# Compressed-branch pages loaded as quarters and turned by VectorE in a paged sparse-attention decoder step

**Profiler page.** The page is one execution under the profiler, slowest core; times in us unless marked ns, Lnnn a source line. Parts: engine busy times, 40 slices in busy tenths (PEclk is TensorE's granted clock), DMA queues, the critical chain, the costliest instruction groups (busy, mean ns, idle before and its releaser), DMA issues. The chain is left out here.

```text
span 2075.2 us, 26135 instructions
## 1 busy us (share of the span) xinstructions
PE 1912.7 (92%) x9695; PEld 1154.3 (56%) x9695; DVE 712.8 (34%) x1620; ACT 473.6 (23%) x1032; POOL 227.0 (11%) x333
## 2 busy tenths in 40 slices
PE   5779999999999999997989999789889999999878
PEld 3345645564655565456864448655555555555467
DVE  3213232323242423240121314167652444444332
ACT  1311211211131112110011011246442333333310
POOL 0000100010001000100000000024352112111000
PEclk8879999999999999998999999779899999999989
DMA  9942561355135422635121236500024444443431
GB/s 299 387 155 72 201 215 43 120 180 187 43 143 183 162 80 106 229 116 219 41 81 41 81 59 245 169 26 2 1 79 186 177 179 173 182 178 123 138 88 43
DMA packets 119388, 281.79 MB, mean 136 GB/s; under 512 B 33320, under 2 KB 41966, under 8 KB 115543
## 3 DMA queue, kind: packets, MB, share of 16 engines
q1 hardware_dynamic: 101100, 170.57, 24.7%
q0 software_dynamic: 12928, 109.54, 13.2%
q10 hardware_dynamic: 5268, 0.36, 0.3%
HBM read 227.79 MB, written 60.86 MB: 139 GB/s over the span
## 5 line engine op out<-in xcount | busy, mean ns | idle before, releaser
L2187 PE MATMUL sample_bank<-area 128*128 128x508 f32 x512 | 234.3, 600 | 4.8 <-DVE area L2428 4.8
L1080 DVE SCALAR_TENSOR_TENSOR mlstm_cring<-mlstm_cring,mlstm_cur_old,mlstm_bank 128x512 f32<-128x512 f32 x128 | 87.1, 743 | 223.4 <-PE mlstm_bank L842 223.4
L2187 PEld LDWEIGHTS sample_bank<-area 128*128 128x128 f32 x512 | 92.0, 190 | 106.6 <-issue 98.7
L1368 PE MATMUL proj_bank<-stage,area 128*128 128x512 f32 x320 | 142.4, 603 | 6.3 <-ACT area L1445 6.3
L760 PE MATMUL mlstm_bank<-h,stage 128*128 128x272 f32 x512 | 126.7, 411 | 15.4 <-issue 10.9
L760 PEld LDWEIGHTS mlstm_bank<-h,stage 128*128 128x128 f32 x512 | 102.0, 200 | 39.3 <-issue 12.6
L815 PE MATMUL mlstm_bank<-h,stage 128*128 128x272 f32 x512 | 121.2, 395 | 0.0
L826 PE MATMUL mlstm_bank<-stage,h 128*128 128x512 f32 x256 | 114.1, 599 | 0.0
L815 PEld LDWEIGHTS mlstm_bank<-h,stage 128*128 128x128 f32 x512 | 96.0, 190 | 27.9 <-issue 9.1
L777 PE MATMUL mlstm_bank<-stage,h 128*128 128x512 f32 x256 | 110.9, 594 | 0.0
L1368 PEld LDWEIGHTS proj_bank<-stage,area 128*128 128x128 f32 x320 | 60.9, 193 | 87.5 <-issue 85.9
(11 more groups left out here) (513 smaller groups left out, 2709.1 us busy)
## 6 DMA issues: line engine op xcount, KB each, us to landing
stage<-in_a_w_in SPq DMA_DIRECT2D x16, 2048.0 KB, 8.9
mlstm_cring<-in_state_C SPq DMA_DIRECT2D x32, 1024.0 KB, 5.5
o_Cs<-mlstm_cring POOLq DMA_DIRECT2D x32, 1024.0 KB, 4.7
stage<-in_a_ada_w SPq DMA_DIRECT2D x4, 2048.0 KB, 12.6
sample_winr<-in_cache_kv_win SPq DMA_DIRECT2D x8, 1024.0 KB, 5.3
o_win_s<-in_cache_kv_win SPq DMA_DIRECT2D x1, 8128.0 KB
stage<-in_w_kv SPq DMA_DIRECT2D x3, 2048.0 KB, 7.7
act_scratch<-mlstm_szt POOLq DMA_DIRECT2D x4, 1088.0 KB, 8.3
```

What stands on the lines that cost most here:

```text
L1080: dve.scalar_tensor_tensor(c, c, cur_old[:, n:n + 1], bank[:, b_big("outer", n * KH + k), :], ALU.mult, ALU.add).then_inc(E["c_new"], 1)
L1368: last = pe.matmul(o, h[:, k, a * P:(a + 1) * P], w[:, k, :], start=(k == 0), stop=(k == KD - 1))
L2187: t = pe.matmul(out, S.w1[:, c, o * 8 + k, :], xt[:, k, :, o:o + M - 1], start=(k == 0 and o == 0), stop=(k == 7 and o == 1))
```

**Timings so far.**

- median of 3 runs: 2077.66 us
- span of the profiled execution: 2075.2 us
- TensorE busy: 1912.7 us (92%)
- VectorE busy: 712.8 us (34%)
- ScalarE busy: 473.6 us (23%)
- GpSimd busy: 227.0 us (11%)
- sample phase, 1555 to 1953 us: TensorE busy: 393.1 of 398 us, granted clock 1.00
- the same stretch: VectorE, ScalarE, GpSimd busy: 162.2, 129.3, 72.7 us

**Reference program.**

```python
def compress(rows, cmp_w1, cmp_b1, cmp_w2, knorm_g):
    L = rows.shape[0]
    M = L // CMP_STRIDE
    sub = rows[:M * CMP_STRIDE].reshape(M, CMP_STRIDE, 2, B_KV_HEADS, B_HEAD_DIM)
    first = jnp.einsum('mpchd,cpde->mche', sub, cmp_w1[:, :CMP_STRIDE])
    second = jnp.einsum('mpchd,cpde->mche', sub, cmp_w1[:, CMP_STRIDE:])
    hid = jax.nn.silu(first[:-1] + second[1:] + cmp_b1[None, :, None, :])
    out = jnp.einsum('mche,ced->mchd', hid, cmp_w2)
    end = jnp.arange(M - 1, dtype=jnp.int32) * CMP_STRIDE + (CMP_LEN - 1)
    return rope(rmsnorm(out[:, 0], knorm_g), end), out[:, 1]
...
            def cmp_sample(n):
                rows = jnp.concatenate([cache_kv_cmp[page_table[n]].reshape(row_shape),
                                        cmp_s[n].astype(cache_kv_cmp.dtype)], axis=0)
                return compress(rows, *cw)
```

**Change tried.** Each partition now holds one quarter (4 tokens, 8 KB) of a block, in four groups of 32 partitions, with four blocks side by side in the free dimension, loaded by four indirect DMAs. VectorE turns one head of 128x1024 elements by one transpose in 32x32 squares, straight into `xt`; keys and values have an `xt` each. `pieces`, the copies of GpSimd, the transposes on TensorE and the copies out of PSUM are gone. The rows of `w1` are loaded in an order that fits the new partitions. In the loop VectorE turns two value heads of sequence n+1 at the start, two ahead of the selection, and the key heads of sequence n+2 two and two around the last sums. The prompt's compression goes the same way with 128x256 elements. The page table is loaded into a second index tile for the quarters by 32 more small DMAs.

```diff
-            for ch in range(2 * BKV):
-                sp.dma_start(rows[:, ch, :].rearrange("m (p d) -> m p d", d=BD), src[:, :, ch, :]).then_inc(E["rows_in"], 16)
+            for q in range(4):
+                sp.dma_start(S.stage[q * 32:(q + 1) * 32, 0:4 * 2 * BKV * BD], src[q]).then_inc(E["rows_in"], 16)
...
+def turn_blocks(dve, out, rows):
+    return dve.transpose(out.rearrange("p k (b i) -> p b k i", i=32), rows)
...
+def load_quarters(pool, I, blk, name, out, loaded):
+    src = I[name].rearrange("g (m q t) c h d -> (g m q) (t c h d)", q=4, t=4)
+    n = 4 * 2 * BKV * BD
+    for b in range(4):
+        pool.indirect_dma_start(out[:, b * n:(b + 1) * n], None, src,
+                                bass.IndirectOffsetOnAxis(ap=blk[:, b:b + 1], axis=0)).then_inc(loaded, 16)
...
             for c in range(2):
-                sp.dma_start(S.w1[:, c], I["cmp_w1"][c].rearrange("(k q) d e -> (q d) k e", q=2)).then_inc(E["w_in"], 16)
+                w1 = I["cmp_w1"][c].rearrange("(s q t) (a j) e -> s q j (t a) e", s=2, q=4, a=2)
+                for s in range(2):
+                    for q in range(4):
+                        sp.dma_start(S.w1[q * 32:(q + 1) * 32, c, s * 8:(s + 1) * 8, :], w1[s, q]).then_inc(E["w_in"], 16)
...
+            quarters = I["page_table"].rearrange("n (b i) -> i n b", i=4)
+            for q in range(4):
+                for m in range(PAGE // CST):
+                    sp.dma_start(S.quarters[q * 32 + m:(q + 1) * 32:PAGE // CST, :, :], quarters,
+                                 allow_slow_non_contiguous=True).then_inc(E["page_in"], 16)
...
-            def copy_pieces(seg, m, before):
...
             def next_rows(m):
-                pool.tensor_copy(S.blk[:, :], S.blocks[:, bass.ds(m, 1)])
+                hold(pool, E["xt_ok"], m * (2 * BKV), E["pass_pool"])
+                pool.tensor_copy(S.blk[:, :], S.quarters[:, bass.ds(m, 1), :].rearrange("p o b -> p (o b)"))
                 pool.drain()
-                load_blocks(pool, I, S.blk, "cache_kv_cmp", S.stage[:, :], E["rows_in"])
+                load_quarters(pool, I, S.blk, "cache_kv_cmp", S.stage[:, :], E["rows_in"])
...
-            def turn_pieces(seg, m, c):
...
-            def products(seg, c, ks):
+            def products(m, c, ks):
                 if ks[0] == 0:
-                    pe.wait_ge(E["out_a"], seg.out_a(6 if c == 0 else 25))
-                    pe.wait_ge(E["out_d"], seg.out_d(7 if c == 0 else 26))
+                    pe.wait_ge(E["xt_ok"], m * (2 * BKV) + (c + 1) * BKV)
...
+                pe.wait_ge(E["hid_ok"], n * 2 + 1)
+                fill_in(0, [0, 1])
                 pe.wait_ge(E["hid_ok"], n * 2 + 2)
...
-                if with_next:
-                    turn_pieces(seg, n + 1, 1)
                 pe.wait_ge(E["top_in"], n + 1)
...
+            def turn_rows(m, c, heads, before=None):
+                if before is not None:
+                    dve.wait_ge(E["hid_mm"], before)
+                if c == 0 and heads[0] == 0:
+                    dve.wait_ge(E["rows_in"], m * 64)
+                for h in heads:
+                    turn_blocks(dve, xts[c][:, :, h, :], rows[:, :, :, c * BKV + h, :]).then_inc(E["xt_ok"], 1)
...
                 dve.drain().then_inc(E["qz_ok"], 1)
+                if after:
+                    turn_rows(n + 1, 1, (0, 1), n * 2 + 2)
                 dve.wait_ge(E["out_mm"], n + 1)
...
+                keys_out(seg, 8)
+                keys_out(seg, 10)
+                if after:
+                    turn_rows(n + 1, 1, (2, 3))
                 dve.wait_ge(E["group_mm"], n + 1)
...
                 dve.tensor_tensor(acc[0:R, 0], acc[0:R, 0], bc(coef[0:R, 0, :], 2, BD), ALU.mult)
+                if after > 1:
+                    turn_rows(n + 2, 0, (0, 1), n * 2 + 3)
                 dve.wait_ge(E["pv_mm"], n + 1)
...
+                if after > 1:
+                    turn_rows(n + 2, 0, (2, 3))
```

More of the change, by code:

```diff
@@ L1549, in _, with compress_pe @@
                 dve.drain().then_inc(E["q_done"], 1)
-def compress_pe(pe, E, it, M, piece, xt, hid, w1, w2, kcv, bank, ident, weights_in=0, between=None):
+def turn_blocks(dve, out, rows):
+    return dve.transpose(out.rearrange("p k (b i) -> p b k i", i=32), rows)
+def compress_pe(pe, E, M, xt, hid, w1, w2, bank, weights_in):
+    n = BKV * (M - 1)
     for c in range(2):
[L1556 to L1570, removed]
+        pe.wait_ge(E["xt_ok"], 4 * c + 4)
         if c == 1:
-            pe.wait_ge(E["hid_ok"], it * 2 + 1)
-        if weights_in and c == 0:
+            pe.wait_ge(E["hid_ok"], 1)
+        else:
             pe.wait_ge(E["w_in"], weights_in)
-        n = BKV * (M - 1)
         for k in range(8):
@@ L1578, in compress_pe @@
                 last = pe.matmul(bank[:, 3, 0:n].rearrange("p (h m) -> p h m", h=BKV), w1[:, c, s * 8 + k, :],
-                                 xt[:, k, :, s:s + M - 1], start=(k == 0 and s == 0), stop=(k == 7 and s == 1))
+                                 xt[:, c, k, :, s:s + M - 1], start=(k == 0 and s == 0), stop=(k == 7 and s == 1))
         last.then_inc(E["hid_mm"], 1)
-    if between:
-        between(2)
-    pe.wait_ge(E["hid_ok"], it * 2 + 2)
+    pe.wait_ge(E["hid_ok"], 2)
     for c in range(2):
@@ L1588, in compress_pe, with compress_act, compress_dve @@
     last.then_inc(E["out_mm"], 1)
-def compress_act(act, E, it, M, xt, hid, b1, ss, bank, eps, between=None):
+def compress_act(act, E, M, hid, b1, ss, bank, eps):
     for c in range(2):
[L1593 to L1601, removed]
+        act.wait_ge(E["hid_mm"], c + 1)
         act.activation(hid[:, c, :, :], bank[:, 3, 0:BKV * (M - 1)].rearrange("p (h m) -> p h m", h=BKV), ACT.Silu,
                        bias=b1[:, c:c + 1]).then_inc(E["hid_ok"], 1)
[L1604 to L1607, removed]
+    act.wait_ge(E["kc_sum"], 1)
     act.activation(ss[0:M - 1, 0:BKV], ss[0:M - 1, 0:BKV], ACT.Sqrt, scale=1.0 / BD, bias=eps[0:M - 1, 0:1]).then_inc(
         E["kc_root"], 1)
-def compress_dve(dve, E, it, M, xt, kcv, ss, tmp, g, C, bank, between=None, last_piece=None):
+def compress_dve(dve, E, M, rows, xt, kcv, ss, tmp, g, C, bank):
     for c in range(2):
[L1614 to L1629, removed]
+        for h in range(BKV):
+            turn_blocks(dve, xt[:, c, :, h, :], rows[:, :, :, c * BKV + h, :]).then_inc(E["xt_ok"], 1)
+    dve.wait_ge(E["out_mm"], 1)
     dve.tensor_copy(kcv[0:M - 1, :], bank[0:M - 1, 4, :])
@@ L1652, in phase_prompt @@
         M = TP // CST
-        rows = S.stage[0:M, :].rearrange("m (c n) -> m c n", c=2 * BKV)
-        n_xt, n_hid = 8 * BKV * M, 2 * BKV * (M - 1)
+        rows = S.stage[:, 0:4 * 2 * BKV * BD].rearrange("p (b t c d) -> p b t c d", b=1, t=4, c=2 * BKV)
+        n_xt, n_hid = 0, 2 * BKV * (M - 1)
         scr = sb("scr", [P, n_xt + n_hid + 4 * BD + P])
-        xt = scr[:, 0:n_xt].rearrange("p (k h m) -> p k h m", k=8, h=BKV)
+        xt = S.spare[:, 0:2 * 8 * BKV * M].rearrange("p (c k h m) -> p c k h m", c=2, k=8, h=BKV)
         hid = scr[:, n_xt:n_xt + n_hid].rearrange("p (c h m) -> p c h m", c=2, h=BKV)
@@ L1755, in _ @@
             pe.transpose(bank[:, 5, 0:2], b1r[:, :], ident[0:2, 0:2]).then_inc(E["b1_tr"], 1)
-            compress_pe(pe, E, 0, M, lambda c, h: rows[:, c * BKV + h, :], xt, hid, S.w1, S.w2, kcv, bank, ident, 80)
+            compress_pe(pe, E, M, xt, hid, S.w1, S.w2, bank, 16 * 19)
             def turn_compressed():
@@ L1889, in _ @@
         def _(dve):
-            compress_dve(dve, E, 0, M, xt, kcv, ss, tmp, S.kg0, C, bank)
+            compress_dve(dve, E, M, rows, xt, kcv, ss, tmp, S.kg0, C, bank)
             dve.wait_ge(E["vcr_zero"], 1)
@@ L1978, in _, with __init__ @@
                     copy_out(u - 3)
-FILLS_ON_ACT = (0, 2, 4, 6, 8, 9, 11, 13, 15, 17, 19, 21, 23, 25, 27, 29)
+KEYS = range(0, 11)
+FILLS = 14
+FILLS_ON_ACT = (0, 1, 3, 5, 7, 9, 11, 13)
 class Fills:
-    def __init__(self, fills, turned, out_a, out_d):
-        self.fills, self.base = fills, (turned, out_a, out_d)
+    def __init__(self, n):
+        self.n = n
     def turned(self, j):
-        return self.base[0] + len([f for f in self.fills if f <= j])
+        return self.n * FILLS + j + 1
     def out_a(self, j):
-        return self.base[1] + len([f for f in self.fills if f <= j and f in FILLS_ON_ACT])
+        return self.n * len(FILLS_ON_ACT) + len([f for f in FILLS_ON_ACT if f <= j])
     def out_d(self, j):
-        return self.base[2] + len([f for f in self.fills if f <= j and f not in FILLS_ON_ACT])
+        return self.n * (FILLS - len(FILLS_ON_ACT)) + len([f for f in range(FILLS) if f <= j and f not in FILLS_ON_ACT])
 def phase_sample(nc, I, S):
@@ L2010, in phase_sample @@
         HW = WIN // 2
-        rows = S.stage[:, :].rearrange("p (a c) -> p a c", a=CST)
-        pieces = sb("pieces", [P, BKV, CST * BD])
+        rows = S.stage[:, :].rearrange("p (b t c d) -> p b t c d", b=4, t=4, c=2 * BKV)
         sel = sb("sel", [P, NPG, KV2])
         winr = sb("winr", [P, TT, KV2])
```

(173 more changed lines are left out.)

80 lines of the change are left out of this document (37 added, 43 removed).

**After the run.** Change in run time: -2.3%.

The changed kernel takes 2030.91 us (median; 2030.32 to 2032.65) against 2077.68 us, a ratio of 0.9773 with a 95% interval of 0.9759 to 0.9787: faster by 46.8 us. The profiled execution spans 2029.7 us where the one before spanned 2075.2 us, 45.5 us less.

The account below looks back on a forecast made before the run. The prediction took TensorE to bound the sample loop. About 38 us from seven turns plus 12 us in the first sequence, less 2 us in the prompt phase, made 48 us saved: 2030 us, range 2010 to 2056 us.

Parts of the forecast that it names:

- The main cause: Sample loop: TensorE, busy 393.1 of 398 us, bounds it; two transpose batches of about 4 us each leave every turn.
- The price of turning one head on VectorE: Added VectorE work in the sample loop: about 1.2 us for each 128x1024 transpose, estimated from a reduction.
- A wait of about 2 us a loop turn for the selected pages: Sample loop: 17 us are left for a load of 14.5 us plus its start, so TensorE waits some 2 us.
- The loop's term: Sample loop: 5 to 6 us off each of seven turns, about 38 us in all.
- The circle of the compressed pages: Sample loop: value heads turned, 13.3 us load, four key heads turned, products; 43 us, close to TensorE's 44 us.
- The first sequence: Start of the sample phase: about 12 us gained, as GpSimd's copies and two transpose batches ahead of the products go.
- The prompt phase: Before the sample phase: about 2 us lost to more small loads of weights.
- The danger named: Sample loop: a VectorE transpose takes about 3.5 us, the page circle grows to 57 us; about 2100 us; slower: chance 0.05.

**Why the prediction came out near the time, and where its terms were off.**

The forecast was 2030 us (2010 to 2056) and 2030.9 us was measured. The main cause it named is the measured one: TensorE bounds the loop over the sample sequences, and the change takes two batches of 32 transposes out of each of its seven turns. A loop turn went from 52.38 us (the forecast read 52.05, from a row that starts within its batch) to 44.76 us, and the loop gave 53.1 us. With two such batches a turn put back on TensorE, and nothing else of the old way, the loop lost 48.9 of the 53.1 us again, and the kernel took 2078.7 us against 2079.0 us before, ratio 1.000 (0.9988 to 1.0013). The missing 4 us fit the batches, which took 3.66 us where the old ones took 3.98. With VectorE's transposes cut to a quarter the kernel stayed at 2031.0 us, so the work moved to VectorE was hidden.

The terms of the sum:

- The price of turning one head on VectorE, taken as 1.2 us from a reduction over 1056 elements at 1253 ns: right, 1219 ns for 128x1024. The Trainium skill, "Vector Engine (DVE) Microarchitecture Reference", section 3.8, says that the transpose mode is pipelined to one element per cycle and lane; the trace agrees in so far as both rows come to 1.19 ns per element and lane.
- A wait of about 2 us a loop turn for the selected pages, which brought the gain of a turn down to 5 to 6 us: wrong. GpSimd's gather starts 0.8 us behind the last product with values, runs for 0.96 us, and the pages land 14.4 us after the issue, 16.2 us in all at most; 17.9 us lie between that product's end and the use, and no turn of the loop shows a wait for these pages. A load of 14.5 us in a gap of 17 us leaves 2.5 us for its start before any wait, so this step did not follow even from its own numbers. The loop's term, 38 us, should have been the two batches themselves: it measured 53.1 us, 7.6 a turn.
- The circle of the compressed pages (value heads turned, next pages gathered, key heads turned, products), put at 43 us beside 44 us of TensorE: right in its total. The last key head is ready 1.4 us ahead of its use in a loop turn of 44.8 us, so the circle takes 43.4 us. The load in it was put at 13.3 us; the pages come 15.4 us after they are asked for. With every transpose on VectorE done twice, a loop turn took 53.4 us and the kernel 2085.6 us, 0.35% (0.19 to 0.50%) more than the kernel before.
- The first sequence, where copies and two batches of transposes stood ahead of the products, put at 12 us: it gave 7.0 us. The estimate left out that TensorE stands for 7.2 us until VectorE has turned the first four heads, and that the first 32 products behind that wait take 15.86 us where they took 13.86 us, at a granted clock of 0.88 instead of 1.00.
- The prompt phase, put at 2 us for the loads of weights: it lost 10.8 us. Of these, 1.8 us lie ahead of the attention. The loads of weights cost what was forecast: counted from the first product of the prompt's compression, TensorE could go on with the weights after 12.4 us where it was 10.3 us. The products behind them took 1.0 us less, as a batch of transposes is gone there, and 0.7 us lie ahead of that part, where traces of kernels with the same code differ by 2.5 us. The other 9.0 us were missed. Most of them come from GpSimd's program order: its wait for 32 more page-table DMAs stands ahead of its scaling of the softmax, and TensorE stood 11.9 us for that. With the page work moved behind 13 units of scaling the kernel took 2023.9 us, and the attention got 6.9 us of the 9.0 back.
- The last sequence, not in the sum: it lost 4.4 us. TensorE's wait for the selected pages grew from 3.39 to 6.81 us, as they landed 21.7 us after the issue and not 18.1 us. Both kernels issue eight loads of output weights beside this gather. Why it landed later after the change no run shows: with the same code at this place it took 19.8 us in one trace and 22.3 us in another.

The sum holds because the errors cancel: 48 us forecast, plus 15.1 from the loop, less 5.0, 8.8 and 4.4, and 0.6 more from the output phase, is the 45.5 us of the traces. The main cause was right; that the number came within 1 us is luck, with two terms that were wrong by 9 and 15 us.

The danger named, a slow transpose on VectorE that makes the page circle the limit, was real and nearer than said: about 2100 us was given for 3.5 us a head, and with each head turned twice, 2.4 us, the kernel already lost more than the gain (2085.6 us). The forecast left out that TensorE's products behind such a wait run at a lower granted clock: it was 0.59 and 0.73 while the eight products behind two waits of 5 to 5.6 us ran, where it was 1.00 in the loop without these waits.

**What to carry to other kernels.**

When one engine is busy for 99% of a stretch, as TensorE was here (393.1 of 398 us), its time is the price: moving the transposes to VectorE, which had room, gave all of their time back, and dropping the copies around them on other engines gave nothing that shows. Before such a move, follow the circle from a buffer's last reader through its reload to its next reader, as it has a length of its own: here 43.4 of the 44.8 us of a loop turn, beside a VectorE that was busy for 57% (127.97 of 224 us). And look where new small DMAs stand in the program of an engine that has other duties: here a wait of 22.2 us for the index of pages that were used some 190 us later held up the softmax.

**What the runs showed that was not expected.**

- The squares were not turned faster on VectorE: 128x1024 elements in 1219 ns are 152 ns for each 128x128, while a batch of 32 on TensorE took 3.98 us, 124 ns each. The Trainium skill, "VectorE: DVE Perf Modes", section "The three transpose paths", gives 311 ns on VectorE against 390 ns on TensorE for 128x128 in bf16; in float32 and in batches, as here, the order is the other way, and the measurement decides. The same section of the Trainium skill says that VectorE turns 32x32 blocks only and no full 128x128. No run here tries a full one: the pages come in as quarters in four groups of 32 partitions, so that 32x32 squares are enough.
- A wait of 5 us cost TensorE more than 5 us. With every transpose on VectorE done twice, the eight products behind such a wait took 5.08 and 6.18 us against 3.57 us without it, and the granted clock while they ran was 0.73 and 0.59 of 2.4 GHz, a mean over the levels of 1.2 and 2.4 GHz.
